# Turning the cached and latent keys ahead of the last query-key-value product in a one-core attention and mixture-of-experts step

## The chip, the cores and the metric

The kernel runs on one core of a Trainium2 chip. The metric is the device time of one execution in microseconds (us). Everything is computed in float32. The engines are TensorE (PE; PEld is its weight load), VectorE (DVE), ScalarE (ACT), GpSimd (POOL) and SyncE (SP), which here only issues transfers. Each engine works through its own instructions in order and waits on semaphores that the others raise.

## The reference

Two layers act on 384 tokens: 128 context tokens (tile 0) and 256 latent tokens (tiles 1 and 2). Layer 0 mixes tokens by grouped-query attention, layer 1 by a pooling mixer; each is followed by a mixture of 32 experts. Shifts, scales and gates come from a conditioning vector through a 1024 x 6144 map per layer. The attention part, cut to what matters:

```python
sh1, sc1, g1, sh2, sc2, g2 = ada_modulation(cond, ada_w[l], ada_b[l])
q, k, v = qkv_projection(modulate(x, norm_g, sh1, sc1), w_qkv, q_g, k_g)   # q and k normed per head
q, k = apply_grid_rope(q, cos, sin), apply_grid_rope(k, cos, sin)          # latent tokens only
k_all = jnp.concatenate([k_ctx, k], axis=1)                                # 128 cached + 256 latent keys
v_all = jnp.concatenate([v_ctx, v], axis=1)
s = jnp.einsum('bqkgd,bskd->bkgqs', q, k_all) * HEAD_DIM ** -0.5
p = jax.nn.softmax(s, axis=-1)
o = jnp.einsum('bkgqs,bskd->bqkgd', p, v_all)
x = x + g1 * (o @ w_o)
x = x + g2 * hierarchical_moe(modulate(x, norm_ffn_g, sh2, sc2), ...)
```

There are 16 query heads and 4 key heads of 64. Context tokens attend to context tokens only.

## The kernel before

**Query-key-value stage.** Nine products, each of one token tile (order 1, 2, 0) by one 512-column third of the weights, 8 accumulating matmuls of 128x512 each. The code numbers them `g` = 0 to 8; this text says product 1 to 9. Product `g` writes PSUM bank `5 + g % 3`. ScalarE copies each to SBUF (L654) and squares its query and key part (L660), then raises `qkv_sq`. VectorE sums the squares of a tile by head (`qk_stats`, L906 and L909), ScalarE takes the root (L677), and VectorE norms and rotates (`qk_norm`).

**Turning.** Scores need queries and keys with the head dimension on partitions. `turn(n)` makes TensorE transposes (128x128, against the identity, L1339) of one group: four for a half of a tile's queries, two for a tile's keys or the cached keys. VectorE copies turned queries out of PSUM (L945), ScalarE turned keys, with four copies for each group (L670). `TURNED` lists seven groups, `TURNED_BANKS` their PSUM banks. Groups 0 and 1 (queries of tile 1) stand behind product 7; groups 2 to 6 (keys of tile 1, cached keys, keys of tile 2, queries of tile 2) behind product 9. GpSimd issues the loads of the cached keys and values (L519, L520) when product 7 has ended, because they land where the first third of the weights stood.

**The conditioning map** is streamed in 24 chunks of 2 MB. `ada(i)` multiplies chunk `i` (16 narrow matmuls, L1278). Chunks 4 to 9 stand behind products 2 to 7, chunk 10 behind the turned keys, chunks 11 to 20 between the attention steps. Three places take turns from chunk 5 on: SyncE issues the load of chunk `i` when chunk `i - 3` has been multiplied. The chunks fall into four sets. A set accumulates in one bank; ScalarE copies it (L642), and `vectors(n)` (8 small matmuls, L1289) spreads its sums over partitions. Set 1 is chunks 4 to 9, in bank 1; its vectors go to bank 0. Set 2 starts with chunk 10, in bank 2.

**Attention.** 24 units (tile 1, then 2, then 0; a key head and a pair of query heads each) run as a software pipeline over 28 steps written out by hand. In step `u` TensorE makes the scores of unit `u` (L1393) into banks 3 and 4 or 5 and 6, then a chunk if `ADA_STEPS` names one (from step 2 on), then transposes the probabilities of unit `u - 2` (L1423, L1430) or multiplies values (L1412). VectorE takes the maximum (L955), ScalarE the exponentials (L689, its first one behind a table load), VectorE divides (L964). The scores of unit `u` wait for the exponentials of unit `u - 2`. In step 3 VectorE also norms tile 0's queries and keys. From step 19 on the output map runs as well (L1452, L1460).

**Experts.** After a norm and a router, 32 experts (3 MB of weights each) run in order through six weight slots. SyncE refills a slot when TensorE has used it, and its first loads wait for marks that TensorE sets at the end of attention and in the router.

Of the kernel before, what the change touches and what calls it, by code (L numbers as in the profile page):

```python
# [133 lines left out]
def build(nc, x_prompt, x_sample, c, cache_k, cache_v, c_ctx, norm_mix_g, norm_ffn_g, ada_w, ada_b,  # L134
# [3 lines left out]
    with ExitStack() as ctx:  # L138
# [37 lines left out]
        def C(name):  # L176
            a, w = _COLS[name]
            return con[:, a:a + w]
# [64 lines left out]
        def set_of(i):  # L243
            return sum(i >= first for first in SETS) - 1
# [25 lines left out]
        ada_mm, ada_copied, ada_vec, mods_ready = map(sem, ("ada_mm", "ada_copied", "ada_vec", "mods_ready"))  # L270
# [3 lines left out]
        qkv_mm, qkv_copied, qkv_sq, qk_ms, qk_std, qkv_done = map(sem, (  # L274
            "qkv_mm", "qkv_copied", "qkv_sq", "qk_ms", "qk_std", "qkv_done"))
        qk_summed = sem("qk_summed")
        qk_mm, qk_copied, k_mm, k_copied = map(sem, ("qk_mm", "qk_copied", "k_mm", "k_copied"))
# [75 lines left out]
        QTILES = (1, 2, 0)  # L353

        TURNED = (("q", 1, 0), ("q", 1, 1), ("k", 1, 0), ("k", 0, 0), ("k", 2, 0), ("q", 2, 0), ("q", 2, 1))
        TURNED_BANKS = (3, 4, 5, 6, 5, 3, 4)

        PT_BANK, PT3_BANK = 1, 7
        POOL_ORDER = tuple(range(KD))
# [253 lines left out]
        def _(act):  # L613
# [25 lines left out]
            def set_copy(n):  # L639

                act.wait_ge(ada_mm, SETS[n + 1])
                A.activation(adas[:, n, :], bank[SET_BANK[n]][:, :], ACT.Copy).then_inc(ada_copied, 1)  # L642
# [7 lines left out]
            for g in range(9):  # L650
                t, n = QTILES[g // 3], g % 3
                act.wait_ge(qkv_mm, g + 1)
                b = bank[5 + g % 3]
                A.activation(qkv[:, t, n * 512:(n + 1) * 512], b[:, :], ACT.Copy).then_inc(qkv_copied, 1)  # L654
                w = min(512, NORMED - n * 512)
                if g >= 3:
                    act.wait_ge(qk_summed, g // 3)
                else:
                    act.wait_ge(xt_mm, 6)
                A.activation(tmp[0][:, n * 512:n * 512 + w], b[:, 0:w], ACT.Square).then_inc(qkv_sq, 1)  # L660
                if g == 8:

                    n_k = 0
                    for (kind, kt, _), b in zip(TURNED, TURNED_BANKS):
                        if kind == "k":
                            n_k += 1
                            act.wait_ge(k_mm, n_k)
                            four = bank[b][:, 0:2 * P].rearrange("p (k t) -> p k t", k=2)
                            for (parity, kv) in ((0, 0), (1, 0), (0, 1), (1, 1)):
                                last = A.activation(kT[64 * parity:64 * parity + 64, kv::2, (kt + 1) * P:(kt + 2) * P],  # L670
                                                    four[64 * kv:64 * kv + 64], ACT.Copy)
                            last.then_inc(k_copied, 1)
                if g == 6:
                    set_copy(1)
                if n == 2:
                    act.wait_ge(qk_ms, g // 3 + 1)
                    A.activation(ss[:, 40:60], ss[:, 20:40], ACT.Sqrt).then_inc(qk_std, 1)  # L677
# [165 lines left out]
        def _(dve):  # L843
# [96 lines left out]
            n = 0  # L940
            for (kind, t, q), b in zip(TURNED, TURNED_BANKS):
                if kind == "q":
# [317 lines left out]
        def _(pe):  # L1260
# [5 lines left out]
            def ada(i):  # L1266

                n = set_of(i)
                c = 30 - 2 * (i - SETS[n])
                if i == 0:  # L1270
                    pe.wait_ge(cond_ready, 2)
                pe.wait_ge(s_adaw[ADA_SIGNAL[i]], 16 * ADA_USE[i])
                out = bank[SET_BANK[n]]
                w = ada_place[ADA_AT[i]].rearrange("p (k n) -> p k n", k=KD)
                for half in range(2):
                    for j in range(4):
                        k = 4 * half + j
                        last = T.matmul(out[32 * j:32 * j + 32, :], condT[:, k, c:c + 32], w[:, k],  # L1278
                                        start=i == SETS[n] and half == 0, stop=i + 1 == SETS[n + 1] and half == 1,
                                        skip_group_check=True)  # L1280
                last.then_inc(ada_mm, 1)

            def vectors(n):

                pe.wait_ge(ada_copied, n + 1)
                a, b = SETS[n], SETS[n + 1]
                out = bank[VECTOR_BANK[n]][:, 8 * a:8 * b].rearrange("p (c j x) -> p j c x", j=4, x=2)
                for j in range(4):
                    last = T.matmul(out[:, j], adas[:, n, j * P:(j + 1) * P],  # L1289
                                    C("sel")[:, 0:2 * (b - a)].rearrange("p (c x) -> p c x", x=2), start=True, stop=True)  # L1290
                last.then_inc(ada_vec, 1)
# [32 lines left out]
            def turn(n):  # L1324

                (kind, t, q), b = TURNED[n], TURNED_BANKS[n]
                if n == 4:
                    pe.wait_ge(k_copied, 1)
                elif kind == "k":
                    pe.wait_ge(qkv_sq, 9)  # L1330
                elif n >= 5:
                    pe.wait_ge(qk_copied, n - 4)
                if t:
                    pe.wait_ge(qkv_done, t)
                else:
                    pe.wait_ge(s_cache, 32)
                src = cache[:, 0] if t == 0 else qkv[:, t, HEADS * HD:NORMED] if kind == "k" else qkv[:, t, 512 * q:512 * q + 512]
                for k in range(4 if kind == "q" else 2):
                    last = T.transpose(bank[b][:, k * P:(k + 1) * P], src[:, k * P:(k + 1) * P], ident)  # L1339
                last.then_inc(qk_mm if kind == "q" else k_mm, 1)  # L1340

            pe.wait_ge(xt_copied, 6)
            for g in range(9):
                t, n = QTILES[g // 3], g % 3
                pe.wait_ge(s_wqkv[n], 16)
                if g >= 3:
                    pe.wait_ge(qkv_sq, g - 2)
                for k in range(KD):
                    if g == 0:
                        pe.wait_ge(h_ready, k + 1)  # L1350
                    if g == 6:
                        pe.wait_ge(h_ready, 2 * KD)
                    last = T.matmul(bank[5 + g % 3][:, :], hT[:, k, t * P:(t + 1) * P], wqkv[n][:, k, :],  # L1353
                                    start=k == 0, stop=k == KD - 1)
                last.then_inc(qkv_mm, 1)
                if g == 0:
                    pe.wait_ge(mods_ready, 1)
                if g == 8:
                    for n in range(2, len(TURNED)):
                        turn(n)  # L1360
                if g in AFTER_QKV:
                    ada(AFTER_QKV[g])
                if g == 6:
                    turn(0)
                    turn(1)
            vectors(1)
            ada(10)
            pe.wait_ge(qk_copied, 4)
            pe.wait_ge(k_copied, 3)

# [13 lines left out]
            for u in range(STEPS):  # L1384
                if u < NU:
                    t, kv, i = UNITS[u]
                    keys = slice(0, P) if t == 0 else slice(P, KEYS)
                    if u >= 2:
                        pe.wait_ge(sc_exp, u - 1)
                    if t == 0:  # L1390
                        pe.wait_ge(side_copied, 3)
                    for j in range(2):
                        last = T.matmul(pairs[u % 2][:, j, 0:keys.stop - keys.start],  # L1393
                                        qT[64 * j:64 * j + 64, 2 * kv + i, t * P:(t + 1) * P],
                                        kT[64 * j:64 * j + 64, kv, keys], start=True, stop=True)
                    last.then_inc(sc_mm, 1)
                if u in ADA_STEPS:
                    ada(ADA_STEPS[u])
                if u in SIDE and SIDE[u][0] == "o":
                    n = SIDE[u][1]  # L1400
# [88 lines left out]
            for l in range(2):  # L1489
# [197 lines left out]
                if l == 0:  # L1687
# [45 lines left out]
                    for i, k in enumerate(POOL_ORDER):  # L1733
                        g = k // 2
# [47 lines left out]
```

## Time and profile before

| | us |
|---|---|
| median of 3 runs | 846.51 |
| lowest and highest run | 845.36, 848.8 |
| profiled execution, whole time | 850.06 |
| profiled execution, span of its instructions | 848.1 |
| TensorE busy in the span | 731.1 (86%) |
| VectorE, ScalarE busy | 350.3 (41%), 141.2 (17%) |
| mean granted TensorE clock | 0.949 of full |

The profile is one execution. Its times count from the first instruction. A granted clock of 1.00 is 2.4 GHz, 0.50 is 1.2 GHz. Shares over the whole span are a mean over stages with different limits; what an edit in one stage is worth is read from the chain of waits there.

### The profile page before, as it was taken

The page shows a single profiled execution, that of the slowest core. Times are in us where ns is not written, and L with a number is a line of the kernel's source. Part 1 is how long each engine was busy: PE and PEld are TensorE (multiplying, and loading weights), DVE is VectorE, ACT ScalarE, POOL GpSimd, SP SyncE. Part 2 cuts the span into 40 slices and gives each one's busy share as a digit, 9 for nine tenths or more (in the row PEclk, how much of TensorE's full clock was granted, in tenths as well). Part 3 has the DMA queues.
Part 4 walks back from the last instruction along what each step waited for, and adds up shares of the span by engine and source line. Part 5 has one row for each costly group of instructions (what it writes and reads, how often), then busy time and mean ns, then how long its engine had stood idle before and what let it go on. Part 6 is the DMA issues. An engine that isn't in the chain of part 4 may idle for free.

```text
span 848.1 us, 13124 instructions
## 1 busy us (share of the span) xinstructions
PE 731.1 (86%) x4646; PEld 408.4 (48%) x4646; DVE 350.3 (41%) x832; ACT 141.2 (17%) x342; POOL 174.4 (21%) x275
## 2 busy tenths in 40 slices
PE   4899989999977999999788877888999999787870
PEld 3333443457946555555445433637655555344430
DVE  2203527753156344444333241756344444323333
ACT  3111144541154000000000001544000000000000
POOL 0000400000002134334323120001243433332220
PEclk9999979999998999999999898798999999999995
DMA  9999739950655999999999995993999999999945
GB/s 349 425 436 423 268 50 396 346 226 1 278 232 170 401 420 414 420 417 420 418 421 420 419 417 210 414 417 126 363 421 411 418 420 422 418 422 420 418 178 223
DMA packets 42268, 294.44 MB, mean 347 GB/s; under 512 B 10904, under 2 KB 12368, under 8 KB 22896
## 3 DMA queue, kind: packets, MB, share of 16 engines
q1 hardware_dynamic: 28672, 272.37, 78.4%
q0 software_dynamic: 10880, 13.26, 5.1%
q10 hardware_dynamic: 2672, 8.21, 2.4%
q8 instruction: 30, 0.49, 0.2%
q14 instruction: 14, 0.11, 0.0%
HBM read 293.24 MB, written 22.02 MB: 372 GB/s over the span
## 4 chain that ended last, share of the span: by engine, by line
PE 64%; DMA 18%; SPq 6%; DVE 5%; issue 4%; ACT 1%; POOL 0%; POOLq 0%; DVEq 0%
PE bank L1614 21%; PE bank L1638 9%; PE bank L1353 8%; DMA adas<-in_moe_w_in 4%; DMA ring<-in_moe_w_in 4%; PE bank L1278 4%; DMA ring<-in_moe_w_out 4%; PE bank L1452 3%; DMA ring<-in_ada_w 3%; PE bank L1587 3%; SPq L382 2%; PE bank L1460 2%; DMA adaw<-results 2%; PE bank L1393 2%; PE bank L1412 2%
## 5 line engine op out<-in xcount | busy, mean ns | idle before, releaser
L1614 PE MATMUL bank<-ring,qkv 128*64 128x256 f32 x1440 | 170.3, 389 | 23.6 <-issue 13.1
L1614 PEld LDWEIGHTS bank<-ring,qkv 128*64 128x64 f32 x1440 | 107.2, 140 | 72.6 <-issue 22.8
L558 POOL DMA_INDIRECT results<-adaw,scur x65 | 66.8, 1028 | 282.5 <-DVE adaw L1142 250.6
L1119 DVE COPY qkv<-bank 128x512 f32<-128x512 f32 x64 | 44.3, 692 | 190.6 <-PE bank L1587 158.4
L814 ACT ACTIVATE qkv<-bank 128x128 f32<-128x128 f32 x64 | 17.7, 277 | 439.1 <-PE bank L1614 427.1
L1638 PE MATMUL bank<-ring,qkv 128*64 128x512 f32 x360 | 87.2, 605 | 1.7 <-DVE qkv L1131 0.9
L548 POOL DMA_INDIRECT adaw<-rows,gcur x57 | 59.1, 1036 | 44.3 <-issue 32.7
L1353 PE MATMUL bank<-ring,hT 128*128 128x512 f32 x144 | 65.2, 609 | 1.3 <-DVE hT L897 1.3
L1131 DVE COPY qkv<-bank 128x128 f32<-128x128 f32 x64 | 18.6, 291 | 77.5 <-PE bank L1623 76.3
L1142 DVE SCALAR_TENSOR_TENSOR adaw<-bank,wcur,adaw 128x512 f32<-128x512 f32 x64 | 48.1, 751 | 2.3
L1139 DVE SCALAR_TENSOR_TENSOR adaw<-qkv,wcur 128x512 f32<-128x512 f32 x64 | 48.1, 751 | 2.3
L1614 PE MATMUL bank<-adaw,qkv 128*64 128x256 f32 x320 | 40.1, 407 | 7.7 <-issue 7.7
L1587 PE MATMUL bank<-con,adaw 128*128 128x128 f32 x260 | 43.3, 290 | 2.8 <-DMA adaw<-rows,gidx 1.4
L1353 PEld LDWEIGHTS bank<-ring,hT 128*128 128x128 f32 x144 | 27.4, 194 | 37.8 <-issue 36.5
L1587 PEld LDWEIGHTS bank<-con,adaw 128*128 128x128 f32 x260 | 27.6, 142 | 27.7 <-issue 27.7
L1638 PEld LDWEIGHTS bank<-ring,qkv 128*64 128x64 f32 x360 | 22.1, 136 | 35.3 <-issue 33.5
L1614 PE MATMUL bank<-xT,qkv 128*64 128x256 f32 x240 | 31.5, 417 | 7.3 <-DMA adas<-in_moe_w_in 4.3
L1614 PEld LDWEIGHTS bank<-adaw,qkv 128*64 128x64 f32 x320 | 25.9, 146 | 18.8 <-issue 8.3
L1623 PEld LDWEIGHTS bank<-con,qkv 128*128 128x128 f32 x64 | 9.0, 141 | 52.7 <-DVE qkv L1125 50.3
L576 POOL DMA_INDIRECT adaw<-rows,gidx x8 | 8.6, 1078 | 120.3 <-DVE gidx L1095 118.5
L689 ACT ACTIVATE ring<-bank,ss 128x384 f32<-128x384 f32 (+1 forms) x48 | 24.0, 505 | 38.2 <-DVE ss L955 38.2
L1638 PE MATMUL bank<-hT,qkv 128*64 128x512 f32 x120 | 30.2, 609 | 0.0
(239 smaller groups left out, 853.4 us busy)
## 6 DMA issues: line engine op xcount, KB each, us to landing
ring<-in_moe_w_in SPq DMA_DIRECT2D x42, 2048.0 KB, 26.7
ring<-in_moe_w_out SPq DMA_DIRECT2D x45, 1024.0 KB, 31.2
adaw<-in_ada_w SPq DMA_DIRECT2D x13, 2048.0 KB, 11.8
ring<-in_ada_w SPq DMA_DIRECT2D x11, 2048.0 KB, 26.0
adaw<-in_moe_w_in SPq DMA_DIRECT2D x10, 2048.0 KB
xT<-in_moe_w_in SPq DMA_DIRECT2D x10, 1536.0 KB
hT<-in_moe_w_out SPq DMA_DIRECT2D x10, 1024.0 KB
ring<-in_attn_w_qkv SPq DMA_DIRECT2D x3, 2048.0 KB, 36.0
```

What stands on the lines that cost most here:

```text
L548: pool.indirect_dma_start(xg[:, b], None, rows, bass.IndirectOffsetOnAxis(ap=gcur[:, b:b + 1], axis=0), bounds_check=row_limit, oob_is_err ...
L558: pool.indirect_dma_start(res, bass.IndirectOffsetOnAxis(ap=scur[:, p, :], axis=0), yout[:, p], None, bounds_check=res_limit, oob_is_err=F ...
L689: last = A.activation(probs[:, u % 4, j, 0:nk], pairs[u % 2][:, j, 0:nk], ACT.Exp, bias=ss[:, 60 + 2 * (u % 2) + j:61 + 2 * (u % 2) + j], ...
L1119: V.tensor_copy(xgT[:, p], bank[2][:, :]).then_inc(xgT_ready, 1)
L1139: V.scalar_tensor_tensor(yout[:, p], gdiff, wcur[:, p, 1:2], glat, ALU.mult, ALU.add).then_inc(y_order, 1)
L1142: V.scalar_tensor_tensor(yout[:, p], bank[4 + p % 2][:, :], wcur[:, p, 0:1], yout[:, p], ALU.mult, ALU.mult)\
L1278: last = T.matmul(out[32 * j:32 * j + 32, :], condT[:, k, c:c + 32], w[:, k], start=i == SETS[n] and half == 0, stop=i + 1 == SETS[n + 1] ...
L1353: last = T.matmul(bank[5 + g % 3][:, :], hT[:, k, t * P:(t + 1) * P], wqkv[n][:, k, :], start=k == 0, stop=k == KD - 1)
L1452: last = T.matmul(bank[WO_BANKS[d % 2]][:, 0:NTOK - CTX], wo[:, k, d * P:(d + 1) * P], hT[:, k, CTX:NTOK], start=k == 0, stop=k == KD - 1)
L1587: last = T.transpose(bank[2][:, i * P:(i + 1) * P], xg[:, q, i * P:(i + 1) * P], ident)
L1614: last = T.matmul(bank[p][64 * a:64 * a + 64, 0:2 * P], xk[:, k % 4, k // 4], w[k // IN_X if b > RING else 0][:, k % IN_X if b > RING else ...
L1638: last = T.matmul(bank[4 + p][64 * a:64 * a + 64, :], hidT[:, p, 64 * j:64 * j + 64], w[j][:, a * 512:(a + 1) * 512], start=j == 0, stop=j ...
```

## The change

The key groups 2 to 4 and the query groups 5 and 6 are turned behind product 8, ahead of product 9. The cached keys go through bank 1 and tile 2's keys through bank 2 instead of banks 6 and 5, with new waits: group 2 for product 7's square, group 3 for the copy of set 1; group 4 no longer waits for the copies of an earlier key group. ScalarE's key copies stand behind product 8's square instead of product 9's. Set 1's vectors and chunk 10 move from ahead of the first scores to behind the scores of unit 1.

```diff
@@ -353,7 +353,7 @@
         QTILES = (1, 2, 0)
 
         TURNED = (("q", 1, 0), ("q", 1, 1), ("k", 1, 0), ("k", 0, 0), ("k", 2, 0), ("q", 2, 0), ("q", 2, 1))
-        TURNED_BANKS = (3, 4, 5, 6, 5, 3, 4)
+        TURNED_BANKS = (3, 4, 5, 1, 2, 3, 4)
 
         PT_BANK, PT3_BANK = 1, 7
         POOL_ORDER = tuple(range(KD))
@@ -658,7 +658,7 @@
                 else:
                     act.wait_ge(xt_mm, 6)
                 A.activation(tmp[0][:, n * 512:n * 512 + w], b[:, 0:w], ACT.Square).then_inc(qkv_sq, 1)
-                if g == 8:
+                if g == 7:
 
                     n_k = 0
                     for (kind, kt, _), b in zip(TURNED, TURNED_BANKS):
@@ -1324,10 +1324,10 @@
             def turn(n):
 
                 (kind, t, q), b = TURNED[n], TURNED_BANKS[n]
-                if n == 4:
-                    pe.wait_ge(k_copied, 1)
-                elif kind == "k":
-                    pe.wait_ge(qkv_sq, 9)
+                if n == 2:
+                    pe.wait_ge(qkv_sq, 7)
+                elif n == 3:
+                    pe.wait_ge(ada_copied, 2)
                 elif n >= 5:
                     pe.wait_ge(qk_copied, n - 4)
                 if t:
@@ -1355,7 +1355,7 @@
                 last.then_inc(qkv_mm, 1)
                 if g == 0:
                     pe.wait_ge(mods_ready, 1)
-                if g == 8:
+                if g == 7:
                     for n in range(2, len(TURNED)):
                         turn(n)
                 if g in AFTER_QKV:
@@ -1363,8 +1363,6 @@
                 if g == 6:
                     turn(0)
                     turn(1)
-            vectors(1)
-            ada(10)
             pe.wait_ge(qk_copied, 4)
             pe.wait_ge(k_copied, 3)
 
@@ -1394,6 +1392,9 @@
                                         qT[64 * j:64 * j + 64, 2 * kv + i, t * P:(t + 1) * P],
                                         kT[64 * j:64 * j + 64, kv, keys], start=True, stop=True)
                     last.then_inc(sc_mm, 1)
+                if u == 1:
+                    vectors(1)
+                    ada(10)
                 if u in ADA_STEPS:
                     ada(ADA_STEPS[u])
                 if u in SIDE and SIDE[u][0] == "o":
```

## Rows read from the trace of the kernel before

**Rows 1.** The page's chain that ended last: share of the span by engine.

```profile
PE 64%; DMA 18%; SPq 6%; DVE 5%; issue 4%; ACT 1%; POOL 0%; POOLq 0%; DVEq 0%
```

**Rows 2.** That chain in order of time around the edit: start us, us, what.

```profile
98.27 1.02 PE bank L1339 x8
99.29 13.75 PE bank L1353 x32
...
116.07 2.39 PE bank L1339 x10
118.46 1.51 PE bank L1289 x8
119.97 3.57 PE bank L1278 x16
123.55 1.61 PE bank L1393 x4
...
125.17 0.97 DVE ss L955
...
126.17 1.24 ACT ring L689 x4
...
127.45 0.92 PE bank L1393 x4
128.37 1.85 PE bank L1278 x16
```

**Rows 3.** Windows: busy us of PE, PEld, DVE, ACT, POOL; PEclk, DMA share, GB/s.

```profile
113.00:116.00 3.00, 0.69 (x5) 0.42 (x4) 0.00 (x0) 2.37 (x6) 0.00 (x0) 0.93 0.00 0
116.00:125.00 9.00, 8.93 (x40) 5.33 (x42) 2.95 (x4) 4.54 (x11) 0.00 (x0) 0.50 0.11 20
137.00:142.00 5.00, 4.80 (x38) 2.28 (x36) 4.80 (x12) 1.51 (x5) 0.00 (x0) 1.00 1.00 429
144.00:235.00 91.00, 90.30 (x572) 59.53 (x573) 42.75 (x110) 32.72 (x104) 1.80 (x1) 1.00 0.57 223
402.00:407.00 5.00, 3.30 (x26) 1.92 (x24) 1.99 (x5) 0.00 (x0) 1.72 (x3) 1.00 1.01 421
```

**Rows 4.** Timeline of ScalarE: start us, us, line, operation, count, [idle before, releaser].

```profile
113.56 0.38 ACT L660 ACTIVATE xtok<-bank 128x256 f32<-128x256 f32 x1
114.47 4.69 ACT L670 ACTIVATE ring<-bank 64x256 f32<-64x256 f32 x12 [0.53 <-PE bank L1339]
120.83 0.22 ACT L677 ACTIVATE ss<-ss 128x20 f32<-128x20 f32 x1 [1.67 <-DVE ss L909]
121.06 1.28 ACT L689 ACT_TABLE_LOAD   x1
```

**Rows 5.** Timeline of VectorE: rotary sum of tile 2, head sums of tile 0.

```profile
97.60 1.49 DVE L933 TENSOR_TENSOR qkv<-qkv,xtok 128x1280 f32<-128x1280 f32 x1
...
119.11 1.48 DVE L906 TENSOR_REDUCE ss<-xtok 128x20 f32<-128x1280 f32 x1
```

**Rows 6.** Cache load: its issue in the timeline; KB, us to landing.

```profile
97.24 0.54 POOL L520 DMA_DIRECT2D ring<-in_cache_v  x1
...
ring<-in_cache_v POOLq DMA_DIRECT2D x1, 128.0 KB, 2.4
```

**Rows 7.** The chain in order of time, earlier: set 0's vectors.

```profile
33.78 1.07 PE bank L1289 x8
```

**Rows 8.** The chunk loads of SyncE's line L377, all 24.

```profile
DMA to landing us min/median/max: 7.6/13.2/40.0
```

**Rows 9.** Timeline of TensorE in steps 4 to 6: chunks 13, 14, first values.

```profile
135.31 1.93 PE L1278 MATMUL bank<-ring,condT 128*32 128x512 f32 x16
...
138.82 1.92 PE L1278 MATMUL bank<-adaw,condT 128*32 128x512 f32 x16
...
144.08 1.08 PE L1412 MATMUL bank<-ring 128*64 128x512 f32 x4 [1.45 <-ACT ring L701]
```

**Rows 10.** The chain in order of time, in layer 0's experts.

```profile
392.17 37.25 DMA adas<-in_moe_w_in
```

## The prediction

> **What bounds the kernel now.** I read the chain that ended last by engine first [rows 1]: TensorE carries 64% of it and transfers 18%, so an edit on TensorE's own order counts where that chain lies on TensorE. Then the same chain in order of time around the edit [rows 2]. Products 8 and 9 of the query-key-value stage run without a gap from 99.29 to 113.04. What follows is not bound by arithmetic: transposes only from 116.07, set 1's vectors, chunk 10, the first scores at 123.55, their maximum on VectorE at 125.17, and ScalarE's first exponentials at 126.17. From the end of product 9 to the first exponential are 13.1 us, and all heads' work stands behind it. The table by stages [rows 3] says why they are so long: from 113 to 116 TensorE works 0.69 of 3 us, then the granted clock is 0.50 (1.2 of 2.4 GHz) from 116 to 125. ScalarE's rows [rows 4] show the wait: square of product 9 until 113.94, then twelve copies of turned keys, and the transposes of tile 2's keys wait for the first four of them. From 144 to 235 TensorE is busy 90.3 of 91 us [rows 3]: whatever starts that stretch earlier ends it earlier.
>
> **The change, part by part.** Five groups (cached keys, two latent tiles' keys, queries of tile 2) make 14 transposes. They move from behind product 9 to between products 8 and 9. Eight transposes take 1.02 at full clock [rows 2], so 14 take 1.79; at half clock 10 took 2.39, so 14 would take 3.35. TensorE has just run dense products, so I take 1.79. Half of 13.75 is 6.88 a product: product 8 ends at 106.17, the groups at 107.95, product 9 at 114.82, 1.78 later than now.
>
> Removed: the wait for product 9's square (113.04 to 113.99) and for the first four key copies (to 116.07). What each group now needs is there: product 7 is copied off, and set 1 is ended, ahead of the transposes at 98.27, eight us before [rows 2]; tile 2's last rotary sum ends at 99.09 [rows 5]; the cache's second half is issued at 97.24 and lands 2.4 later, at 99.64 [rows 6]. The first group ends at 106.42, so the cached keys have 6.8 us of cover; without it every us of lateness holds product 9, which stands behind the transpose in TensorE's queue, and all after it.
>
> The twelve copies (4.69 [rows 4]) move with the groups: behind product 8's copy and square, about 107.3 to 112.0. ScalarE's next job is product 9's copy at 114.8, so they cost nothing; with that 2.8 gone they would delay the head sums. VectorE's two query copies move to a stretch where it has nothing to do. Today they hold its square sums until 119.11 [rows 5], 0.65 after the last transposes.
>
> What ends last then is the chain of head statistics, not the scores. From the end of product 9: square done 0.90 later (113.94 less 113.04), hand-over 0.05, sums and scaling until the root 1.72 (119.11 to 120.83), root and table load until an exponential may start 1.51 (120.83, 121.06 plus 1.28) [rows 4, 5]. Together 4.18: first exponential at 114.82 + 4.18 = 119.00. The scores are no later: 114.82 + 0.92, VectorE's maxima after the sums at about 117.4, done at 118.4. Against 126.17 that is 7.17 us earlier.
>
> The moved vectors and chunk 10 cost nothing if they fit. Two units of scores at 0.92, vectors 1.07 [rows 7] and a chunk 1.85 [rows 2] end at 119.58. The third unit waits for the first exponentials, 119.00 + 1.24 = 120.24: cover 0.66. At half clock from the vectors on they would end at 116.66 + 1.51 + 3.57 = 121.74 and cost 1.5. TensorE comes from dense products, so I take nothing, and keep the 1.5.
>
> Chunk 10's end also issues SyncE's load of chunk 13: 119.6 in place of 123.5, only 3.9 earlier than now, while its use comes 7.17 earlier. A chunk load lands after 7.6 at the least [rows 8]; it must land before its use today, 135.31 less 123.54 = 11.8 after issue [rows 2, 9]. Chunk 13 then lands between 127.2 and 131.4 and is wanted at 128.14. I take 7.6, because the transfers stand almost idle then (share 0.11 from 116 to 125 [rows 3]). Chunk 14 is issued at about 123.1; 2 MB at the 429 GB/s of rows 3 are 4.9, so it lands 4.9 behind chunk 13, at 132.1; wanted 131.65. The 0.45 is covered: TensorE waits 1.45 for ScalarE at 144.08 [rows 9]. All later loads are issued by chunks that move by the whole.
>
> How much of the 7.17 does an execution without profile show? The half clock is inside it. **If TensorE keeps full clock there,** the old order reads: ten transposes 116.07 to 117.35, vectors to 118.42, chunk 10 to 120.27, scores to 121.19, first exponential 1.01 later at 122.20. The gain is 3.2. If the clock falls only after the transposes, the old order ends 117.35 + 1.51 + 3.57 + 1.61 + 1.01 = 125.05, gain 6.05. So a fall gives 6.0 to 7.2, no fall 3.2. A stretch with 1.70 us of idle kept its clock in this trace, between 402 and 407 [rows 3]; ours has 2.3 and lost it. I think a fall likely, not sure. The three runs spread over 3.4 us, and their median lies 3.55 below the profiled execution, so some probably lack a loss that the profile has. I take 6.2 for the median.
>
> The Trainium skill, page "TensorE: Matmul & The Clock Gate", Part 1, says that the chip watches activity on a schedule that a kernel's start doesn't reset, so the place of a change of clock differs from run to run. By that rule the loss at 116 isn't in every execution, and those without it would give 843.3. One profile can't show this.
>
> **Sum.** 850.06 less 7.17 is 842.9 for the profiled execution. For the median of the runs, 846.51 less 6.2 is 840.3.
>
> **Rivals.**
> No fall: the old order usually keeps its clock, gain 3.2, time 843.3. For it: the kept clock between 402 and 407, and the median below the profile. Against: the stretch does lose it here. Chance 0.25.
>
> Chunk 13 late: it lands 11.8 after issue, 3.2 after its use, and half of the gain is gone: 846.51 - 6.2 + 3.2 = 843.5. It decides above 8.5 us of landing. Against: it is the only load under way. Chance 0.08.
>
> Swallowed: the expert stage waits for weights anyway (37.25 at 392.17 [rows 10]), so an earlier attention ends in a longer wait: 846.5. Against: those loads are issued by marks that TensorE sets at the end of attention and at the router, and move with it. Chance 0.04.
>
> Slower: the cached keys hold product 9. The point is a landing 9.2 us after issue (106.42 less 97.24); beyond it each us is lost, at 15.4 the gain is gone, at 19.6 the kernel is 0.5% slower, at 20 it takes 846.51 - 6.2 + 10.8 = 851.1. For it: chunk loads of 2 MB land up to 40.0 after issue [rows 8]. Against: this one is 128 KB on its own queue and took 2.4. Chance 0.04.
>
> **How the numbers follow.** The forecast has 0.58; 0.01 is left for what I don't see. A measurement here tells about 0.5% (4.2 us) from no change. Faster by more: nearly all of the forecast, three in ten of no fall and of the late chunk (run-to-run scatter), 0.66. Slower 0.04. Within: 0.30. The range reaches from the full 7.2 with 1.3 of scatter, 838.0, to no fall or a late chunk with about one us of scatter, 844.5; the forecast's own is 839 to 842.
>
> **What the profile after would show.** Fourteen transposes between the two products, without idle, and no idle between product 9 and the first scores; the twelve key copies ended near 112; first exponential near 119.0, with the root and the table load directly ahead of it; granted clock 1.00 from 113 to 125; the third scores released by ScalarE, not by chunk 10; chunk 13 used near 128 without a wait; attention's end and the router about 7 earlier. Wrong if TensorE waits at the cached keys or at chunk 13 or 14, if the clock falls behind the vectors, or if the old order in its usual executions doesn't lose its clock: then only about 3 remain.

## The result and the profile after

The changed kernel's median is 844.88 us (20 runs, 841.21 to 847.43). The kernel before, timed beside it, has 849.38 (20 runs, 845.36 to 854.64); the three runs shown ahead of the prediction are among them. The ratio is 0.9948, with a 95% interval from 0.9932 to 0.9965. On 849.38 that is 4.4 us faster, between 3.0 and 5.8. The profiled execution took 845.33 us with a span of 843.3; before it was 850.06 with 848.1. The forecast was 840.3, and its range ended at 844.5: the median lies 0.4 above it.

The page's chain that ended last, share of the span by engine, beside [rows 1]:

```profile
PE 65%; DMA 18%; DVE 6%; SPq 6%; issue 3%; ACT 1%; POOL 0%; POOLq 0%; DVEq 0%
```

The same chain in order of time around the edit (start us, us, what), to be laid beside [rows 2]:

```profile
97.73 6.87 PE bank L1353 x16
104.60 1.53 PE bank L1339 x14
106.13 6.88 PE bank L1353 x16
...
113.03 0.60 ACT qkv L654
113.63 0.28 ACT xtok L660
...
113.94 1.50 DVE ss L906
...
115.46 0.19 DVE ss L909
...
115.67 0.22 ACT ss L677
...
115.91 1.28 ACT L689
...
117.20 1.25 ACT ring L689 x4
...
118.49 0.92 PE bank L1391 x4
119.41 1.85 PE bank L1278 x16
```

The chain, which ran through two products, two waits with copies on ScalarE, transposes, vectors and a chunk, now reads product, fourteen transposes, product, and then has no TensorE row at all until the third scores. The head statistics ended last: copy and square of product 9 on ScalarE, head sums on VectorE, root, table load, first exponential. From the end of product 9 (113.01) to that exponential (117.20) are 4.19 us; the prediction said 4.18.

Windows of the profile after (busy us of PE, PEld, DVE, ACT, POOL; PEclk, DMA share, GB/s). The first three answer to [rows 3]:

```profile
113.00:116.00 3.00, 3.00 (x24) 1.87 (x28) 2.03 (x3) 1.19 (x4) 0.00 (x0) 1.00 0.00 0
116.00:125.00 9.00, 7.84 (x65) 2.51 (x54) 6.53 (x14) 6.22 (x18) 0.00 (x0) 1.00 0.75 277
135.00:226.00 91.00, 90.26 (x571) 59.49 (x572) 42.82 (x110) 32.83 (x104) 1.80 (x1) 1.00 0.57 228
234.00:240.00 6.00, 6.00 (x11) 1.64 (x10) 4.51 (x16) 3.61 (x6) 0.00 (x0) 0.55 0.72 306
```

TensorE works all of the three us behind product 9 (0.69 of them before), and the granted clock stays at 1.00, the 2.4 GHz level, up to 125, where it was 0.50 from 116 on. The dense stretch behind has the same length and starts and ends 9 us earlier.

ScalarE's timeline, beside [rows 4]:

```profile
105.61 4.70 ACT L670 ACTIVATE ring<-bank 64x256 f32<-64x256 f32 x12
...
115.67 0.22 ACT L677 ACTIVATE ss<-ss 128x20 f32<-128x20 f32 x1 [1.76 <-DVE ss L909]
115.91 1.28 ACT L689 ACT_TABLE_LOAD   x1
```

TensorE's timeline, beside [rows 9], with the first idle times behind product 9:

```profile
114.42 1.06 PE L1289 MATMUL bank<-con,adas 128*128 128x12 f32 x8
115.41 1.92 PE L1278 MATMUL bank<-ring,condT 128*32 128x512 f32 x16
118.49 0.92 PE L1391 MATMUL bank<-ring 64*128 64x384 f32 x4 [1.16 <-ACT ring L689]
...
126.35 1.92 PE L1278 MATMUL bank<-ring,condT 128*32 128x512 f32 x16
...
131.03 1.93 PE L1278 MATMUL bank<-adaw,condT 128*32 128x512 f32 x16 [1.11 <-DMA adaw<-in_ada_w]
...
135.13 1.08 PE L1413 MATMUL bank<-ring 128*64 128x512 f32 x4 [0.52 <-ACT ring L701]
```

The twelve key copies end at 110.3, ahead of product 9's copy. The third scores wait 1.16 for ScalarE, so vectors and chunk 10 were hidden. Chunk 13 starts at 126.35 without a wait. Chunk 14 waits 1.11 for its load, and the wait that stood in front of the first values shrinks from 1.45 [rows 9] to 0.52.

**Where the profiled gain went.** Mark by mark, after against before: product 8 starts 1.56 earlier (before lost clock near 37 us, long before the edit), the norm behind attention 8.96 earlier, the first expert's products 6.6, the landing of the weight load that the chain follows longest in layer 0 [rows 10] 6.0, the end of the span 4.8. So 8.96 less 1.56, or 7.40, was gained at the edit, and part was gone in the router: its sixteen logit products took 8.15 us here and 6.64 before, in a stretch whose granted clock was 0.55 (last window above). For the profiled execution the prediction had 842.9; 845.33 is 2.4 above it.

### The profile page after: what moved, and what is told of

The parts are those of the page before. It is cut to its first block, busy times and chain, and to the rows that moved or that the text cites. A ratio compares the mean times of both kernels' runs of the same rounds, so it can differ in the third digit from the quotient of the medians.

```text
span 843.3 us, 13123 instructions
## 1 busy us (share of the span) xinstructions
PE 729.7 (87%) x4646; PEld 408.8 (48%) x4646; DVE 350.4 (42%) x832; ACT 141.5 (17%) x342; POOL 174.9 (21%) x275
## 4 chain that ended last, share of the span: by engine, by line
PE 65%; DMA 18%; DVE 6%; SPq 6%; issue 3%; ACT 1%; POOL 0%; POOLq 0%; DVEq 0%
PE bank L1615 21%; PE bank L1639 10%; PE bank L1353 7%; DMA adas<-in_moe_w_in 4%; DMA ring<-in_moe_w_in 4%; DMA ring<-in_moe_w_out 4%; PE bank L1278 3%; PE bank L1453 3%; PE bank L1588 3%; DMA ring<-in_ada_w 3%; SPq L382 2%; PE bank L1502 2%; PE bank L1461 2%; PE bank L1413 2%; PE bank L1624 1%
## 5 line engine op out<-in xcount | busy, mean ns | idle before, releaser
L1615 PE MATMUL bank<-adaw,qkv 128*64 128x256 f32 x320 | 38.4, 395 | 7.4 <-issue 7.4
L576 POOL DMA_INDIRECT adaw<-rows,gidx x8 | 8.6, 1080 | 123.3 <-DVE gidx L1095 121.5
```

The source lines that it names most:

```text
L1615: last = T.matmul(bank[p][64 * a:64 * a + 64, 0:2 * P], xk[:, k % 4, k // 4], w[k // IN_X if b > RING else 0][:, k % IN_X if b > RING else ...
```

## Theories

**Theory 1.** The old order's loss of clock has a different size in each execution, because the place at which the clock falls differs. The profile of before caught the longest case. The usual gain is then between "no fall" (3.2) and the full one (7.2), and nothing is given back.

**Theory 2.** The loss is always the long one and about 7 us are always won, but a later stage waits for something that did not move and takes some 2.6 us back.

**Theory 3.** As theory 2, with the router named: its logit products come at another place against the clock, and the change makes them slower every time.

## Experiments

**Unchanged kernels, profiled again.** Five more executions of each.

> The kernel before, unchanged, for a second profile. Theory 1 (the loss of TensorE's clock behind product 9 happens in a part of the executions only): about four looks in ten show a granted clock of 0.50 for some us between product 9 and the first scores, with the first exponentials 12 to 13 us behind the end of product 9; the others keep 1.00 there and have them 9.2 us behind it. Theory 2 (the loss is always there and 2 to 3 us of the gain are given back later in the program): every look shows the loss and some 13 us.

> As the first look at the kernel before: theory 1, clock kept in about six of ten looks and 9.2 us from product 9 to the first exponentials there; theory 2, clock lost in every look and some 13 us.

> As the first look at the kernel before: theory 1, clock kept in about six of ten looks and 9.2 us from product 9 to the first exponentials there; theory 2, clock lost in every look and some 13 us.

> The kernel before, unchanged, a fifth profile. From four profiles so far (13.1, 10.6, 10.5 and 8.9 us from the end of product 9 to the first exponentials): somewhere from 8.9 to 13.1, more often near 10.5 than near 13.

> The kernel before, unchanged, a sixth profile: from 8.9 to 13.1 us from the end of product 9 to the first exponentials, more often near 10.5 than near 13.

> The changed kernel, unchanged, for a second profile. Both theories: first exponentials 4.2 us behind the end of product 9 and full clock there, whatever happens elsewhere. If the new order lost its clock in a part of the executions (a third possibility), the third scores would wait for chunk 10 and come later than 5.5 us behind product 9.

> The changed kernel, unchanged, a third profile. In two profiles of it, and in one with the turns alone moved, 41.2 to 41.8 us pass from the start of the norm behind attention to the first expert's products; in six profiles of the kernel before 38.8 to 41.2, five of them under 39.8. Theory 3 (the changed kernel loses TensorE's clock more often in the router and gives 1.5 to 2 us back there): 41 or more again. Theory 1 (chance of the execution; the code there is the same): mostly 38.8 to 39.8.

> The changed kernel, unchanged, a fourth profile; norm to first expert: theory 3, 41 us or more; theory 1, mostly 38.8 to 39.8.

> The changed kernel, unchanged, a fifth profile; norm to first expert: theory 3, 41 us or more; theory 1, mostly 38.8 to 39.8.

> The changed kernel, unchanged, a sixth profile; norm to first expert: theory 3, 41 us or more; theory 1, mostly 38.8 to 39.8.

From the start of ScalarE's copy of product 9 to the first exponential, from the timelines of all twelve profiles (before's first column is the profile shown ahead of the prediction; the last line is the wait less the after kernel's 4.17, less the 1.53 of transposes that now stand ahead of product 9):

```
before, us to first exponential  13.10  10.53  10.50   8.85  11.90  12.03   mean 11.15
before, chunk 10, us              3.64   3.60   3.53   1.92   3.18   3.31
after, us to first exponential    4.17   4.16   4.17   4.17   4.16   4.17
gain                              7.40   4.83   4.80   3.15   6.20   6.33   mean  5.45
```

The two shapes that differ most from the profile of before, in TensorE's timeline, each with a window (columns as above) of its granted clock. First the third of the five further profiles:

```profile
118.35 1.31 PE L1339 MATMUL bank<-con,qkv 128*128 128x128 f32 x10 [1.42 <-ACT ring L670]
119.50 0.96 PE L1289 MATMUL bank<-con,adas 128*128 128x12 f32 x8
120.39 1.92 PE L1278 MATMUL bank<-ring,condT 128*32 128x512 f32 x16
122.24 1.56 PE L1393 MATMUL bank<-ring 64*128 64x384 f32 x8
...
113.00:125.00 12.00, 8.42 (x52) 4.30 (x50) 4.65 (x6) 7.72 (x19) 0.00 (x0) 1.00 0.15 31
```

Then the first of them:

```profile
116.08 1.31 PE L1339 MATMUL bank<-con,qkv 128*128 128x128 f32 x10 [1.42 <-ACT ring L670]
117.23 0.96 PE L1289 MATMUL bank<-con,adas 128*128 128x12 f32 x8
118.12 3.60 PE L1278 MATMUL bank<-ring,condT 128*32 128x512 f32 x16
121.66 1.56 PE L1393 MATMUL bank<-ring 64*128 64x384 f32 x8
...
113.00:125.00 12.00, 7.94 (x49) 3.83 (x48) 4.80 (x7) 8.31 (x21) 0.00 (x0) 0.86 0.20 55
```

The program and the idle times are the same. In one execution all of it runs at full clock (gain 3.15, the "no fall" of the prediction), in the other only chunk 10 is slow, and in the profile of before transposes, vectors, chunk and scores all were. After the change all six agree within 0.01 us. That is theory 1 as written above. As it was put on record it was too simple: it had two cases, some 9.2 us or 12 to 13, with the loss in four executions of ten. The first three further profiles gave 10.5 twice and 8.85, and five of the six executions lost clock. Theory 2 expected some 13 us in every execution, and none of the five further profiles has them.

What becomes of the gain inside attention, from the start of product 8 to the start of the norm behind attention, from TensorE's timelines:

```
before, us  136.29  133.73  133.70  132.06  135.10  135.22   mean 134.35
after, us   128.89  128.89  128.90  128.90  128.89  128.89   mean 128.89
```

Against after, each execution of before takes longer here by the gain listed for it above, within 0.02 us; the mean difference is 5.46. So attention gives nothing back.

For theory 3, from the norm behind attention to the first expert's products: before 39.24, 39.54, 41.21, 38.78, 39.70, 39.53 (mean 39.7); after 41.61, 41.15, 38.85, 39.39, 41.51, 39.35 (mean 40.3). The logit products took 6.64 to 7.16 in the six of before, and 8.15, 8.16, 7.00, 6.76, 8.25, 6.92 after. The 1.5 that the first pair of profiles showed is in three of six executions after and in none of six before: 0.6 on the mean, and not in every execution, as theory 3 would have it. The twelve profiled executions differ by 6.0 in the mean of their spans (848.3 less 842.3).

**Before, with TensorE kept busy in the two waits.** Three products of constants are written into a bank that nobody reads then; all else is computed as before. If theory 1 holds, this takes out the clock's part and leaves that of the order.

```diff
                 if g == 8:
+                    T.matmul(bank[0][:, :], ident, con[:, 0:512], start=True, stop=True)
                     for n in range(2, len(TURNED)):
+                        if n == 4:
+                            T.matmul(bank[0][:, :], ident, con[:, 0:512], start=True, stop=True)
+                            T.matmul(bank[0][:, 0:256], ident, con[:, 0:256], start=True, stop=True)
                         turn(n)
```

> The kernel before with TensorE kept busy in its two waits behind product 9: one 128x512 product of constants (0.86 us) ahead of the turned keys and one and a half (1.3 us) ahead of tile 2's keys, into a bank that nothing reads. Both fit into the waits. The profile shows the clock kept at 1.00 from 113 to 125 and the first exponentials 9.2 us behind product 9. Theory 1 (clock lost in about four of ten executions before): 1.5 us faster than before, ratio 0.998. Theory 2 (lost always): 4 us faster less what is given back later, ratio 0.9955 to 0.997. If the clock behind product 9 costs nothing: ratio 1.000.

Measured: 848.01 (12 runs), ratio 0.9981, interval 0.9958 to 1.0005. Its windows, as above:

```profile
113.00:116.00 3.00, 2.90 (x11) 1.35 (x10) 0.00 (x0) 1.01 (x3) 0.00 (x0) 1.00 0.00 0
116.00:125.00 9.00, 7.19 (x49) 3.88 (x49) 5.06 (x8) 7.59 (x21) 0.00 (x0) 1.00 0.30 86
```

In this one profile the clock stays at 1.00 and the first exponential comes 8.85 behind the copy, the same as in the one execution of before that kept its clock. So the order alone is worth 8.85 - 4.17 - 1.53 = 3.15. On the mean of the six profiles the clock is worth 11.15 - 8.85 = 2.30 more. In time: 849.3, before's median in the 35 runs beside these kernels, to 848.0 by the clock, and to 844.9 by the order, though the first step's interval includes no change.

**The turns alone.** Transposes ahead of product 9, vectors and chunk 10 where they were (an edit of the changed kernel).

```diff
+            vectors(1)
+            pe.wait_ge(k_copied, 3)
+            ada(10)
             pe.wait_ge(qk_copied, 4)
-            pe.wait_ge(k_copied, 3)
...
-                if u == 1:
-                    vectors(1)
-                    ada(10)
```

> The changed kernel with set 1's vectors and chunk 10 put back ahead of the first scores (chunk 10 waits for the last key copy, which ended before product 9). The scores then start 1.07 + 1.85 = 2.9 us behind product 9 and the first exponentials 4.9 us behind it, against 4.2 in the changed kernel: 0.7 slower than the change, some 3.8 us faster than before, ratio 0.9955. A rival, that the place of the vectors and of chunk 10 carries most of the gain: then ratio 0.998 or above.

Measured: 845.68 (12 runs), ratio 0.9953, interval 0.993 to 0.9975. The chain in order of time behind product 9:

```profile
112.86 0.79 PE bank L1289 x8
113.66 1.85 PE bank L1278 x16
115.51 0.87 PE bank L1393 x4
...
116.41 0.97 DVE ss L955
...
117.40 1.24 ACT ring L689 x4
```

The first exponential is 4.50 behind the copy, where 4.9 was expected and the whole change has 4.17. Now the scores and their maxima end last, by 0.33. The turns carry nearly all of the gain.

**Vectors and chunk alone.** Turns behind product 9 as before, vectors and chunk 10 behind the second scores (an edit of the kernel before).

```diff
-            vectors(1)
-            ada(10)
             pe.wait_ge(qk_copied, 4)
             pe.wait_ge(k_copied, 3)
...
+                if u == 1:
+                    vectors(1)
+                    ada(10)
```

> The kernel before with only set 1's vectors and chunk 10 moved behind the scores of unit 1; the turns stay behind product 9. The first exponentials then wait for the head sums, which wait for VectorE's query copies: 8.2 us behind product 9 at full clock, 9.3 with the clock lost. Theory 1 (loss in about four of ten executions): 1.0 to 3.8 us faster, about 2.0 in the median, ratio 0.9975. Theory 2 (loss always, give-back later): 3.8 less what is given back, ratio about 0.997. The rival that this part carries most: ratio 0.995.

Measured: 852.87 (12 runs), ratio 1.0041, interval 1.0017 to 1.0066: slower, where a gain was expected. That expectation fell. TensorE's timeline shows how:

```profile
119.35 2.93 PE L1391 MATMUL bank<-ring 64*128 64x384 f32 x8 [1.92 <-ACT ring L670]
122.21 1.88 PE L1289 MATMUL bank<-con,adas 128*128 128x12 f32 x8
124.02 3.64 PE L1278 MATMUL bank<-ring,condT 128*32 128x512 f32 x16
127.59 1.57 PE L1391 MATMUL bank<-ring 64*128 64x384 f32 x4
...
136.54 1.92 PE L1278 MATMUL bank<-ring,condT 128*32 128x512 f32 x16 [0.38 <-DMA ring<-in_ada_w]
...
141.45 1.92 PE L1278 MATMUL bank<-adaw,condT 128*32 128x512 f32 x16 [1.34 <-DMA adaw<-in_ada_w]
```

and one window of it:

```profile
118.00:128.00 10.00, 8.65 (x34) 4.05 (x36) 4.72 (x8) 5.14 (x14) 0.00 (x0) 0.54 0.00 0
```

Vectors and chunk had stood in the wait for the last key copies. With them gone TensorE idles 1.92 there, the clock is 0.54 behind it, and the chunk runs at half speed in front of the third scores, which start at 127.59 although the exponentials that they need were done at 123.3. The load of chunk 13 is issued where chunk 10 ends, at 127.72 and not 123.6, and chunks 13 and 14 wait for their weights. The first exponential itself came early, 8.91 behind the copy. An estimate of the clock's share in this one profile: two units of scores, vectors and chunk 10 took 4.40 us at full clock in the profile after (112.93 to 117.33). At that pace the chunk would have ended at 119.35 + 4.40 = 123.75, so some 3.8 of the 4.3 us that the third scores come late are half clock.

**The vectors alone.** Is it the move of chunk 10 that costs? Before, with only the vectors moved:

```diff
-            vectors(1)
             ada(10)
...
+                if u == 1:
+                    vectors(1)
```

> The kernel before with set 1's vectors alone behind the scores of unit 1; chunk 10 stays ahead of the first scores, and the turns behind product 9. Theory A (moving both lost 5 us inside attention because chunk 10 ended later, so that chunk 13 was issued 4 us later and chunks 13 and 14 came late, and the third scores stood behind chunk 10): without that move chunk 13 is issued about when it is before, no wait for a chunk in steps 4 and 5, ratio 0.996 to 1.000. Theory B (the vectors between the scores of units 1 and 2 are what costs): as slow as with both moved, ratio 1.004.

Measured: 846.18 (12 runs; before there 849.07), ratio 0.9982, interval 0.996 to 1.0004. TensorE's timeline:

```profile
117.17 1.92 PE L1278 MATMUL bank<-ring,condT 128*32 128x512 f32 x16
...
134.76 1.92 PE L1278 MATMUL bank<-adaw,condT 128*32 128x512 f32 x16 [0.74 <-DMA adaw<-in_ada_w]
```

With chunk 10 back at its place the loss is gone and the first exponential is 8.38 behind the copy. The medians lie 2.9 apart, but the interval includes no change, so no gain is shown. This profile kept its clock (1.00 from 113 to 125), so it does not show by itself how much of the loss was clock and how much the chunk's place; the estimate above is the only measure of that.

**After, with TensorE kept busy in the norm behind attention.** A 256-column and a 512-column product of constants, into a bank that nobody reads, in the two waits ahead of each router.

```diff
                 last.then_inc(st_mm, 1)
+                T.matmul(bank[0][:, 0:256], ident, con[:, 0:256], start=True, stop=True)
                 pe.wait_ge(std_ready, m * 2 + 1)
...
                 last.then_inc(st_mm, 1)
+                T.matmul(bank[0][:, :], ident, con[:, 0:512], start=True, stop=True)
                 pe.wait_ge(root_ready, m + 1)
```

> The changed kernel with TensorE kept busy in the two waits of the norm ahead of each router (a 128x256 and a 128x512 product of constants into a bank that nothing reads then). In the profile of the changed kernel the router's 16 logit matmuls took 8.15 and 6.86 us at a clock partly 0.50; at full clock 5.1 to 5.8. If clock losses here are what differs between executions, the norm keeps its clock and the kernel is 1 to 3 us faster than the changed one, ratio to before 0.9915 to 0.993. If the fillers only delay the norm's own short matmuls: 0.2 to 0.8 slower than the changed one, ratio 0.9955.

Measured: 844.02 (12 runs), ratio 0.9949, interval 0.9924 to 0.9973, against 0.9948 for the change alone. In its chain the logit products read

```profile
235.32 7.03 PE bank L1504 x16
```

and in the first further profile of the change, at the same place,

```profile
235.31 8.16 PE bank L1502 x16
```

so one us of that loss can be absent. But three of six executions of the change without these products have 6.76 to 7.00 there too, so this profile does not show that they did it. The clock over the logit products was 0.76, not full, and the expected 1 to 3 us did not come.

## Why the prediction missed

**The order of work: right.** Fourteen transposes at 1.79, measured 1.53. The cache: the second load, which the transposes wait for too, was issued at 95.68 and landed 2.3 later, more than 6 ahead of the cached keys' transposes at 104.65, so no wait. Key copies done "near 112", measured 110.3. First exponential 4.18 behind product 9, measured 4.19, with the root and the table load directly ahead of it. Clock 1.00 from 113 to 125. Third scores released by ScalarE at 118.49; the cover of chunk 10 said 0.66, measured 1.16: the chunk ended 4.3 behind product 9 where the sum had 4.76. Chunk 13 without a wait. Chunk 14 late by 1.11, said 0.45: its sum was short, yet the wait of 1.45 covered it as said (0.52 left). Attention's end and the router "about 7 earlier": without the 1.56 by which product 8 already led, the norm that opens the router comes 7.40 earlier, the first expert's products 5.0.

**The step that failed.** "So a fall gives 6.0 to 7.2, no fall 3.2 … I take 6.2 for the median", and behind it "846.51 less 6.2 is 840.3". Two sizes in it were off, and they make the whole miss of 4.6 (844.88 less 840.3). The base: 846.51 was the median of three runs, and twenty have 849.38, which makes 2.87. The gain: 4.50 between the medians in place of 6.2, which makes 1.70. I read the median's 3.55 under the profiled execution as a sign that runs lack the loss; with twenty runs that distance is 0.68, and the reading had no ground. With the base of twenty runs the same 6.2 would have forecast 843.2.

**Why 6.2 was too much.** I priced a kept clock, and falls only from the transposes or from the vectors on. Six profiles show 3.15, 4.8 twice, 6.2, 6.3 and 7.4: the fall also begins as late as the chunk (4.8), and it ends at different places. Their mean is 5.45. The comparison of idle sums, 1.70 us with the clock kept against 2.3 with it lost, was no ground for a likely fall: the same idle times stand in the execution of before that kept its clock. The Trainium skill's page "TensorE: Matmul & The Clock Gate", Part 1, had it that the place of a change of clock differs from run to run; the six profiles agree. The rival beside it, "no fall" at 3.2, is one of them to 0.05 us. The cases deserved to be a spread around 5, not one value with a rival of one in four.

**From the gain to the time.** The mean spans of the six profiles of each kernel differ by 6.0, and the marks say where. 1.0 arises ahead of product 8 (start 99.7 before, 98.7 after), where the code is the same. 5.46 arise from there to the norm. Behind the norm the changed kernel takes 0.4 longer (614.7 and 614.3), while each kernel alone scatters over some 4 us there. So the profiles put the change at 5.0 us, and the runs at 4.4, between 3.0 and 5.8. Not settled is whether the router gives something back every time: 0.6 by the two means, but six against six do not show it.

**Swallowed, misread.** The 37.25 us at 392.17 [rows 10] are no wait of TensorE. They are a load from issue to landing, and TensorE was busy 30.3 of them (a window of before, and TensorE's timeline at its end):

```profile
392.17:429.42 37.25, 30.30 (x213) 16.08 (x209) 14.37 (x31) 1.39 (x5) 12.36 (x20) 1.00 1.01 417
...
429.47 3.85 PE L1614 MATMUL bank<-xT,qkv 128*64 128x256 f32 x18 [2.09 <-DMA adas<-in_moe_w_in]
```

TensorE waited 2.09 us for it, and 2.1 in the changed kernel. The load landed 6.0 earlier where the first expert's products came 6.6 earlier, so the rival rightly counted for little, and theory 2 is not needed for the time.

## What to carry to other kernels

Work that needs nothing from the last product of a dense stretch belongs ahead of that product: it is done there without a wait, and the wait behind the product shrinks to the one chain that truly needs it. A small piece of work that stands in a wait can have a second duty. Chunk 10 kept TensorE at work there and issued the next load on time: moved away with the vectors while the wait was still there, it made the kernel 0.4% slower, and with the vectors moved alone that loss was gone. When a loss shown in one profile depends on the clock, profile the old kernel several times before pricing what its removal brings, and don't build on the median of three runs when half a per cent matters.

## What the runs showed of the hardware

The same idle times in the same program cost between nothing and 4.25 us (13.10 less 8.85) by the clock in six executions: chunk 10, sixteen products of 128*32 by 128x512, took 1.92 us in one of them and 3.18 to 3.64 in the others. And a TensorE that was busy all of 6.00 us, on the router's logit products (128*36 by 128x384), had a granted clock of 0.55 there (the last window of the profile after): the busy share of a stretch does not tell its clock.
